# Third layer of a three-layer network: compressed heads as one block-diagonal step, a compression product with the keys held still, modulation rows without GpSimd

**Trace summary.** The page is one execution under the profiler, slowest core; times in us unless marked ns, Lnnn a source line. Parts: engine busy times, 40 slices in busy tenths (PEclk is TensorE's granted clock), DMA queues, the critical chain, the costliest instruction groups (busy, mean ns, idle before and its releaser), DMA issues.

```text
span 1164.5 us, 16285 instructions
## 1 busy us (share of the span) xinstructions
PE 1062.4 (91%) x6622; PEld 947.4 (81%) x6622; DVE 696.5 (60%) x1299; ACT 450.0 (39%) x716; POOL 72.1 (6%) x80
## 2 busy tenths in 40 slices
PE   6999869999999999869999999779979968999997
PEld 5877659999887887659999987677767758999985
DVE  2656576777647456566777755592765455555543
ACT  3445333333332455323333334332454344333331
POOL 5100010000001100010000000360000000000000
PEclk9999989999999999998999999886997797999999
DMA  8643039998754643028988753641410025666550
GB/s 260 220 133 109 1 106 283 262 265 276 250 180 120 196 163 109 1 72 256 284 256 268 274 182 102 177 143 63 143 40 1 1 73 135 184 184 185 181 181 36
DMA packets 191274, 185.06 MB, mean 159 GB/s; under 512 B 7098, under 2 KB 160853, under 8 KB 191200
## 3 DMA queue, kind: packets, MB, share of 16 engines
q1 hardware_dynamic: 188288, 175.85, 49.1%
q0 software_dynamic: 2768, 7.84, 2.3%
q10 hardware_dynamic: 144, 0.33, 0.1%
HBM read 182.94 MB, written 1.06 MB: 158 GB/s over the span
## 4 chain that ended last, share of the span: by engine, by line
PE 79%; DVE 13%; ACT 4%; issue 2%; POOL 1%; DMA 1%; SPq 0%; POOLq 0%; DVEq 0%; ACTq 0%
PE ps L951 14%; PE ps L992 11%; PE ps L993 11%; PE ps L994 11%; PE ps L1290 5%; PE ps L929 4%; PE ps L1039 4%; PE ps L930 4%; PE ps L931 4%; DVE wl L1624 3%; PE ps L1053 2%; ACT wh L1401 1%; DVE probs L1841 1%; POOL rs L2216 1%; PE ps L1244 1%
## 5 line engine op out<-in xcount | busy, mean ns | idle before, releaser
L1624 DVE TENSOR_TENSOR wl<-raw,wh 128x2048 fp32r<-128x2048 f32 (+5 forms) x147 | 319.8, 2178 | 220.4 <-ACT wh L1401 220.2
L1401 ACT ACTIVATE wh<-raw 128x2048 fp32r<-128x2048 f32 (+5 forms) x147 | 268.1, 1824 | 458.7 <-PE ps L994 248.2
L992 PE MATMUL ps<-xh,wh 128*128 128x256 f32 x1056 | 303.4, 287 | 3.3 <-DVE xl L1642 2.0
L993 PE MATMUL ps<-xl,wh 128*128 128x256 f32 x1056 | 302.2, 286 | 0.0
L994 PE MATMUL ps<-xh,wl 128*128 128x256 f32 x1056 | 302.2, 286 | 0.0
L992 PEld LDWEIGHTS ps<-xh,wh 128*128 128x128 f32 x1056 | 206.5, 196 | 4.4 <-issue 4.4
L993 PEld LDWEIGHTS ps<-xl,wh 128*128 128x128 f32 x1056 | 206.4, 195 | 0.0
L994 PEld LDWEIGHTS ps<-xh,wl 128*128 128x128 f32 x1056 | 206.3, 195 | 0.0
L929 PE MATMUL ps<-wh,xh 128*128 128x384 f32 (+5 forms) x288 | 109.9, 382 | 16.0 <-DVE xl L1636 6.5
L1425 ACT ACTIVATE probs<-probs,nmx 128x256 f32<-128x256 f32 (+2 forms) x144 | 62.0, 431 | 109.7 <-DVE nmx L1844 109.7
L930 PE MATMUL ps<-wl,xh 128*128 128x384 f32 (+5 forms) x288 | 103.2, 358 | 0.0
(11 more groups left out here) (247 smaller groups left out, 1274.5 us busy)
## 6 DMA issues: line engine op xcount, KB each, us to landing
raw<-in_w_down SPq DMA_DIRECT2D x33, 1024.0 KB, 5.0
adaw<-in_w_ada SPq DMA_DIRECT2D x24, 1024.0 KB, 7.3
raw<-in_w_gate SPq DMA_DIRECT2D x44, 512.0 KB, 4.3
raw<-in_w_up SPq DMA_DIRECT2D x44, 512.0 KB, 5.7
raw<-in_w_gate_up SPq DMA_DIRECT2D x44, 512.0 KB, 5.1
raw<-in_w_in SPq DMA_DIRECT2D x12, 768.0 KB, 4.7
raw<-in_w_in SPq DMA_DIRECT2D x8, 1024.0 KB, 5.2
raw<-in_w_o SPq DMA_DIRECT2D x8, 1024.0 KB, 5.0
```

Of the source, the lines that this page charges most:

```text
L992: mm(o, a[:, v, k, :], xh[:, k, :], start=k == 0, stop=False)
L993: mm(o, a[:, v, k, :], xl[:, k, :], start=False, stop=False)
L1401: me.go(activation(wh[:, m % NW, 0:n], raw[:, ITEM[item] % NRAW, 0:n], ACT.Copy), wh_ready)
L1624: me.go(V.tensor_tensor(wl[:, m % NW, 0:n], raw[:, ITEM[item] % NRAW, 0:n], wh[:, m % NW, 0:n].bitcast(F32), ALU.subtract), wl_ready)
```

**Starting point.**

| what | value |
|---|---|
| median of three runs | 1167.42 us (1166.64 to 1168.0) |
| the profiled execution | 1166.33 us, span 1164.5 us |
| busy over the span | PE 91%, PEld 81%, VectorE 60%, ScalarE 39%, GpSimd 6% |
| chain that ended last, by engine | PE 79%, DVE 13%, ACT 4%, issue 2%, POOL 1%, DMA 1% |
| mean granted TensorE clock | 0.949 |

**Task.**

```python
def _compress(k, pe, w1, b1, w2, b2):
    ...
    blocks = k[:, idx] + pe[:, None, :]                  # 15 blocks of 32 tokens, 16 apart
    flat = jnp.transpose(blocks, (0, 3, 1, 2, 4)).reshape(b, g, n_cmp, CMP_LEN * dh)
    hid = jax.nn.gelu(flat @ w1 + b1)                    # 2048 -> 128
    return hid @ w2 + b2                                 # 128 -> 64

def _nsa_group(...):
    ...
    kc = _compress(_rope(k_cmp.reshape(b, s, g_, dh), cos, sin), cmp_pe[0], ...)
    vc = _compress(v_cmp.reshape(b, s, g_, dh), cmp_pe[1], ...)
    mask_c = cmp_end[None, :] <= tpos[:, None]
    p_c = _masked_softmax(jnp.einsum('bsgrd,bgnd->bgrsn', qg, kc) * scale, mask_c)
    o_cmp = jnp.einsum('bgrsn,bgnd->bsgrd', p_c.astype(vc.dtype), vc).reshape(b, s, NSA_HEADS, dh)
    ...
    o = gt[:, :, 0] * o_cmp + gt[:, :, 1] * o_s + gt[:, :, 2] * o_w
    return o.reshape(b, s, NSA_HEADS * dh)

def second_block(x, c, ...):
    mod = (c_act @ w_ada[l] + b_ada[l])[:, None, :]
    sh_m, sc_m, ga_m, sh_f, sc_f, ga_f = jnp.split(mod, 6, axis=-1)
    h = _rms_norm(x, g_pre_mix[l]) * (1.0 + sc_m) + sh_m
    y = _hybrid_mixer(h, ...)          # the heads above, and eight heads ("dsa") over the top 64 keys of an index
    x = x + ga_m * _rms_norm(y, g_post_mix[l])
    h = _rms_norm(x, g_pre_ffn[l]) * (1.0 + sc_f) + sh_f
    x = x + ga_f * _rms_norm(_swiglu(h, ...), g_post_ffn[l])
```

**Modification.** The eight compressed jobs leave the list of jobs. In their place come one step of scores (`cmpS`, at job 7: for each of four pairs of heads and each half of the tokens one product of both heads' queries with a block-diagonal tile of keys, 32 columns; one softmax over all eight heads on VectorE, and one exponent on ScalarE), one of transposes (`cmpT`, at job 9) and one of values (`cmpV`, at job 12: for each half of the tokens one product with a block-diagonal tile of values, 512 columns). The branches for `cmp` in the functions of the jobs go.
The compression holds 33 key columns still (15 blocks and a gap, twice, and the column of the position term) and moves 128 columns of the weights past them, 32 times; the result is copied and transposed (`cmp1T`). GpSimd's sums for the position term become two copies of 16 columns.
The gain rows come from products of a broadcast column of the modulation, held still, with the identity; GpSimd's scaled identities go. The stages of the top keys (`top`) move closer together, the `dsa` jobs come 8 places earlier in the list, and the small weights of the compression move to another buffer.

```diff
     put("cmpvalid", tok >= 31)
+    put("cmpblock", (p // 32 == np.arange(8)[None] % 4) & (p // 16 % 2 == np.arange(8)[None] // 4))
     put("biasscale", np.where(p < A_H, 1 / SC_A, 1 / SC_B))
...
     for h in range(8):
-        out.append(Job("cmp", (h % 4, 64 * (h // 4)), None, 64, ("cmp", 0), SC_A, ("vcmp", h // 4), h, 2, h == 7))
-    for h in range(8):
-        out.append(Job("dsa", (4 + h // 2, 64 * (h % 2)), (8 + h // 2, 64 * (h % 2)), 64, ("dsa", 0), SC_A, ("vd", h), h, 3, h == 7))
+        out.append(Job("dsa", (4 + h // 2, 64 * (h % 2)), (8 + h // 2, 64 * (h % 2)), 64, ("dsa", 0), SC_A, ("vd", h), h, 2, h == 7))
     return out
 JOBS = {L: jobs_of(L) for L in range(3)}
 JOB0 = {0: 0, 1: len(JOBS[0]), 2: 2 * len(JOBS[0])}
-OBANK = {0: {0: 6, 1: 2, 2: 6}, 1: {0: 6, 1: 2, 2: 6}, 2: {0: 6, 1: 2, 2: 6, 3: 2}}
+OBANK = {0: {0: 6, 1: 2, 2: 6}, 1: {0: 6, 1: 2, 2: 6}, 2: {0: 6, 1: 2, 2: 2, 3: 6}}
+SUMS_AT = {0: {0: 0, 1: 1, 2: 0}, 1: {0: 0, 1: 1, 2: 0}, 2: {0: 0, 1: 1, 2: 0, 3: 2}}
 YBANK = {0: (0, 1, 2, 3), 1: (0, 1, 2, 3), 2: (0, 1, 6, 7)}
...
     win(3, 1, 0)
-    add(("wl", "win", 3, 0), ("cmp1",))
+    add(("wl", "win", 3, 0), ("cmp1", 0))
     win(3, 1, 1)
-    add(("wh", "win", 3, 1), ("lg", 6), ("lg", 7), ("gelu",), ("kd",), ("vd",), ("gates",))
+    add(("wh", "win", 3, 1), ("lg", 6), ("lg", 7), ("cmp1", 1), ("kd",), ("vd",))
     win(4, 0, 0)
-    add(("wl", "win", 3, 1), ("window_rope",))
+    add(("wl", "win", 3, 1), ("cmp1T",), ("gelu",), ("gates",), ("window_rope",))
     win(4, 0, 1)
...
     add(("nT", 2), ("nT", 3))
-    for k in range(6, 35):
+    for k in range(6, 27):
         job(k)
-        if k in (6, 8, 10, 12, 14, 16):
-            add(("top", k // 2))
+        if k in (6, 7, 8, 11, 13, 15):
+            add(("top", {6: 3, 7: 4, 8: 5, 11: 6, 13: 7, 15: 8}[k]))
+        if k == 7:
+            add(("cmpS",))
+        if k == 9:
+            add(("cmpT",))
         if k == 10:
             add(("out", 0, 0), ("out", 0, 1))
+        if k == 12:
+            add(("cmpV",))
         if k == 18:
             add(("out", 1, 0), ("out", 1, 1))
         if k == 19:
             add(("out", 1, 2), ("out", 1, 3))
-        if k == 26:
-            add(("out", 2, 0), ("out", 2, 1))
-        if k == 27:
-            add(("out", 2, 2), ("out", 2, 3))
-        if k == 28:
+        if k == 20:
+            add(("out", 3, 0), ("out", 3, 1))
+        if k == 21:
+            add(("out", 3, 2), ("out", 3, 3))
+        if k == 22:
             add(("ht", 0, 0), ("ht", 0, 1))
-        if k in (30, 31, 32, 33):
-            add(("wo", k - 30, 0))
-    add(("out", 3, 0), ("out", 3, 1), ("wo", 0, 1), ("wo", 1, 1), ("ht", 1, 0), ("ht", 1, 1), ("wh", "wo", 0), ("wl", "wo", 0))
+        if k in (24, 25):
+            add(("wo", 2 * k - 48, 0), ("wo", 2 * k - 47, 0))
+    add(("out", 2, 0), ("out", 2, 1), ("wo", 0, 1), ("wo", 1, 1), ("ht", 1, 0), ("ht", 1, 1), ("wh", "wo", 0), ("wl", "wo", 0))
     return out
...
         dup = cbuf[:, :, 1024:1536]
-        w_uk, w_c2, w_uv = ut[:, 19:21, :], ut[:, 20, 128:256], cT[:, 1:3, :]
-        w_uk = w_uk.rearrange("p a n -> p (a n)")[:, 0:384]
+        vblk = spare[:, 0:512].rearrange("p (h d) -> p h d", h=8)
+        cprobs, cpT = spare[:, 512:768], spare[:, 768:1024]
+        hidT = spare[0:33, 1024:1280]
+        vrep = spare[:, 1280:1344]
+        w_uk, w_c2, w_uv = spare[:, 2048:2432], spare[:, 2432:2560], cT[:, 1:3, :]
         w_uv = w_uv.rearrange("p a n -> p (a n)")
...
                 if L == 2 and j.col == 0:
-                    for key in {"slc": (("nT", 0), ("nT", 1), ("nT", 4)), "win": (), "cmp": (("cmp2",),), "dsa": (("nT", 2), ("nT", 3), ("nT", 7), ("nT", 8))}[j.kind]:
+                    for key in {"slc": (("nT", 0), ("nT", 1), ("nT", 4)), "win": (), "dsa": (("nT", 2), ("nT", 3), ("nT", 7), ("nT", 8))}[j.kind]:
                         wait_done(pe, key)
...
-                wide = P if j.kind != "cmp" and not j.last and (j.col + 2) * HD <= 512 else HD
+                wide = P if not j.last and (j.col + 2) * HD <= 512 else HD
                 o = slice(j.col * HD, j.col * HD + wide)
                 src = pT[:, n % 2, :]
-                if j.kind == "cmp":
-                    for t in range(TT):
-                        ins = mm(ps[:, b + t, o], src[0:NCMP, t * P:(t + 1) * P], value_of(j, t), start=True, stop=True)
-                        if j.last:
-                            fill(ins, ("o", L, j.group, t))
-                else:
-                    ins = mm(ps[:, b, o], src[:, 0:P], value_of(j, 0, wide), start=True, stop=True)
-                    if j.last:
-                        fill(ins, ("o", L, j.group, 0))
-                    mm(ps[:, b + 1, o], src[:, P:S], value_of(j, 0, wide), start=True, stop=False)
-                    ins = mm(ps[:, b + 1, o], src[:, S:384], value_of(j, 1, wide), start=False, stop=True)
-                    if j.last:
-                        fill(ins, ("o", L, j.group, 1))
+                ins = mm(ps[:, b, o], src[:, 0:P], value_of(j, 0, wide), start=True, stop=True)
+                if j.last:
+                    fill(ins, ("o", L, j.group, 0))
+                mm(ps[:, b + 1, o], src[:, P:S], value_of(j, 0, wide), start=True, stop=False)
+                ins = mm(ps[:, b + 1, o], src[:, S:384], value_of(j, 1, wide), start=False, stop=True)
+                if j.last:
+                    fill(ins, ("o", L, j.group, 1))
...
+                pe.wait_ge(ev("mod"), 1)
                 for v in range(2):
-                    pe.wait_ge(ev("diag", v), 1)
                     for h in range(2):
                         b = claim(("G", v, h))
                         for c in range(4):
-                            o = (4 * h + c) * P
-                            ins = mm(ps[:, b, c * P:(c + 1) * P], ones[:, :], spare[:, D * v + o:D * v + o + P], start=True, stop=True)
+                            k = 4 * h + c
+                            ins = mm(ps[:, b, c * P:(c + 1) * P], aff[:, 2 + v, k:k + 1].broadcast_to([P, P]), ident, start=True, stop=True)
                         fill(ins, ("G", v, h))
...
-            def compress_hidden():
-
-                wait_done(pe, ("nT", 5))
-                wait_done(pe, ("nT", 6))
-                b = claim(("cmp1",))
+            def compress_hidden(v):
+
+                wait_done(pe, ("nT", 5 + v))
+                pe.wait_ge(ev("pe_columns"), 1)
+                pe.wait_ge(s_w1[v], 32)
+                b = claim(("cmp1",)) if v == 0 else U.bank["cmp1",]
+                for c in range(16):
+                    a = S * (15 + 3 * v) + 2 * c
+                    keys = ut[:, :, :].rearrange("p s n -> p (s n)")[:, a:a + 16 * 32 + 1:16]
+                    ins = mm(ps[0:33, b, P * v:P * v + P], keys, w1[v][:, c // 8, P * (c % 8):P * (c % 8) + P], start=c == 0, stop=c == 15)
+                if v:
+                    fill(ins, ("cmp1",))
+
+            def turn_hidden():
+
+                wait_done(pe, ("cmp1",))
+                b = claim(("cmp1T",))
                 for v in range(2):
-                    pe.wait_ge(s_w1[v], 32)
-                    for c in range(16):
-                        keys = ut[:, 15 + 2 * v:17 + 2 * v, 2 * c:2 * c + 16 * (NCMP - 1) + 1:16]
-                        w = w1[v][:, c // 8, P * (c % 8):P * (c % 8) + P]
-                        mm(ps[:, b, 32 * v:32 * v + 30].rearrange("p (g n) -> p g n", g=2), w, keys, start=c == 0, stop=c == 15)
-                for v in range(2):
-                    pe.wait_ge(ev("pe_sum"), v + 1)
-                    ins = mm(ps[:, b, 32 * v + 30:32 * v + 31], spare[:, v * P:(v + 1) * P], ones[:, 0:1], start=True, stop=True)
-                fill(ins, ("cmp1",))
+                    ins = nc.tensor.transpose(ps[:, b, 64 * v:64 * v + 33], hidT[:, P * v:P * v + P], ident[0:33, 0:33])
+                fill(ins, ("cmp1T",))
...
                     mm(ps[64 * g:64 * g + 64, b, 0:NCMP], w_c2[:, 0:64], hid[:, 3, NCMP * g:NCMP * (g + 1)], start=True, stop=True)
-                for g in range(2):
-                    ins = mm(ps[0:NCMP, b, 64 + 64 * g:128 + 64 * g], hid[:, 3, 30 + NCMP * g:30 + NCMP * (g + 1)], w_c2[:, 64:128], start=True, stop=True)
-                fill(ins, ("cmp2",))
+                fill(mm(ps[:, b, 64:128], hidx[:, :], w_c2[:, 64:128], start=True, stop=True), ("cmp2",))
+
+            def compressed_scores():
+
+                wait_done(pe, ("nT", 0))
+                wait_done(pe, ("nT", 1))
+                wait_done(pe, ("cmp2",))
+                b = claim(("sc",))
+                for t in range(TT):
+                    for r in range(4):
+                        o = P * t + 32 * r
+                        ins = mm(ps[:, b, o:o + 32], ut[:, r, t * P:(t + 1) * P], kblk[:, :], start=True, stop=True)
+                fill(ins, ("sc",))
+
+            def turn_compressed_probs():
+
+                pe.wait_ge(ev("cmp_probs"), 1)
+                b = claim(("cpt",))
+                for t in range(TT):
```

(162 more changed lines are left out.)

5 lines of the change are left out of this document (removed).

**After the run.** Faster: a run takes 2.5% less time than it did.

The changed kernel takes 1137.8 us (median of four runs, 1137.21 to 1138.03) where the kernel before, timed with it, takes 1167.03 us (1165.4 to 1168.0): a ratio of 0.9749, 95% interval 0.9735 to 0.9763, or 29.2 us less.

The account below looks back on a forecast made before the run. The prediction took TensorE to bound the third layer's mixer, its clock halving during narrow products. Gains of 17 + 4 + 5 + 5 + 1.5, or 32 us, less about 2 for waits, gave 30 us: 1137 us, range 1126 to 1149.

Parts of the forecast that it names:

- 2 us for waits: Third layer's mixer: about 2 us taken off the summed gain for waits on weight splits and VectorE.
- GpSimd's sums slow VectorE: Ahead of the compression: without GpSimd's sums, TensorE's wait of about 5 us should mostly go.
- The normalisation gains 1.5 us: Ahead of the third layer: with the scaled identities gone, the normalisation gains about 1.5 us.
- The compression takes 7 instead of 11 us: Compression: 32 products with the wide side moving save 4 us; if the clock stays up, work behind loses about 5 less.
- Replacing the eight compressed jobs by one batch: Attention jobs: about 20 us of jobs and 5 of low clock go, about 4 and 4 return; net about 17 us.
- The low stretch that the forecast tied to the compressed jobs: Behind the compressed jobs: the clock stays low for some 3.5 dsa jobs, which lose about 5 us.
- The way to the other side: Loop: narrow scores at job 7 pull the clock down, taking back 34 us, near 1171 us; slower had chance 0.03.

**Why the total was right, and its terms were not.**

The forecast was 1137 us; 1137.8 was measured. The main cause is that between the third layer's first transposes and its first attention job TensorE was idle for 11.3 us instead of 19.0, and ran at half clock for about 10 us instead of 37 (summed over windows of 1 us). That part took 93.3 us instead of 112.4, which is 19.1 of the 29.1 us. The other 9.3 us were won from the first job to the end of the span, called the loop here: products went, and the time at half clock fell from about 51 to 40 us, but TensorE's idle time rose from 30.1 to 35.3 us. The forecast had 13.5 us ahead of the first job, if its 2 us for waits are taken off there, and 17 in the loop. One was 5.6 too small and the other 7.7 too large; that the total came out right is luck.

- **GpSimd's sums slow VectorE, a gain of 5 us: right, too small.** With the sums of the weights on GpSimd alone put back, the first job came 8.4 us later. Two additions of 128x128 and 128x256 took 3.44 us beside GpSimd's work, as they had in the kernel before (3.38), where without it they take 0.76. The forecast counted TensorE's wait behind them (5.14 us), but not the low clock that follows the wait (0.70 on the mean of the 9 us behind it). The trace shows the small steps ending with GpSimd's instructions, not running at a lower rate: two scalings that began at 769.52 us lasted 3.71 us together, where GpSimd's pair that had begun at 769.38 lasted 3.76, and each scaling ends 0.1 us behind one of the pair. A weight split that VectorE began at 773.14 us, 0.08 ahead of GpSimd's next instruction, took 1.80 us, as it does without GpSimd's work. The Trainium skill, "SBUF — State Buffer", section "SBUF: two separate sides", says that the two engines share a pair of ports as an exclusive lock, held for a whole instruction, against VectorE's steps with two inputs in SBUF or in a two-port mode. The trace agrees.
- **The normalisation gains 1.5 us from the scaled identities' absence: right.** It takes 0.75 us in the changed kernel, and 2.38 with the identities scaled by GpSimd again; at the first job 1.1 us of that were left.
- **The compression takes 7 instead of 11 us because its wide side now moves, and the clock stays up behind it, 9 us together: right in size, wrong in cause.** From the product's start to the first job the changed kernel takes 35.2 us, the kernel before 45.7, so 10.4 us less. GpSimd's sums alone have no share in that: with them put back it took 35.4. But with the 128x128 weights held still again and 33 columns moving, each half took 3.66 and 3.77 us, with the keys held still 3.71: the shape changes nothing in the product's own time, and the first job came only 1.8 us later. The order counts for more: the new one splits the product in two halves with ordinary products between them. With the halves in one stretch again (weights still, no work on GpSimd) the clock went from 1.00 to 0.50 within it, the 64 records took 9.69 us, and the first job came another 4.4 us later; the GELU stands earlier in that order too, as in the kernel before. The 11 us of the kernel before are then read as about 7 us of work at a mean clock of 0.62. I had read the lower clock as a consequence of narrow products that the new shape would cure; both shapes keep the clock in pieces of 3.7 us. Whether the keys held still would keep it in one stretch was not tried.
- **The parts do not add up alone.** Undone one by one, they cost 8.4, 1.1, 1.8 and 4.4 us ahead of the jobs, 15.7 of 19.1. The other 3.4 were not isolated. They have the size of a further piece at half clock: the kernel before has 27 us more of it ahead of the first job than the changed one, the sums alone bring 7 and the halves in one stretch with the weights held still 14, and the 7 us left over cost about half (an estimate). In the kernel before the wait and the narrow products stand together, and the product took 11.16 us instead of 9.69; that this is the reason is argued, not shown.
- **Replacing the eight compressed jobs by one batch (a step of scores, one of transposes, one of values) is worth 17 us: wrong, it is 9.4.** The forecast took 20 us off for the jobs and 5 for the low clock behind them, and put 4 back for the batch's products and 4 for VectorE and waits. With the compressed heads as eight jobs again, at their old place and with the old order of the loop, and the new compression and gain rows kept, the loop took 329.3 us instead of 319.9. The batch's price was sized well: without compressed heads at all the loop was 8.0 us shorter. The low stretch that the forecast tied to the compressed jobs was there, too: with the eight jobs back the clock was at half from about 874 to 905 us. The step that failed is that the loop would then run at full clock. In the changed kernel the clock is at half from about 853 to 867 us, after TensorE had been idle for 1.97 us: three jobs and the batch's values take 14.2 us there (852.86 to 867.03), where three jobs at about 2.1 us and the values at half of their 3.57 us would be about 8, an estimate. So some 6 us were lost in a stretch that had no counterpart at half clock in the kernel before, whose loop was at 1.00 from 857 to 887 us.
- **The way to the other side: the batch's narrow scores would pull the clock down for the rest of the loop.** They did not: their 16 records took 1.94 us, and the clock was 1.00 through them and until the wait behind. And without the batch the loop had a stretch at half clock too, 867 to 886 us, after a wait of 2.15 us for VectorE. So both of these falls come behind a wait of TensorE, one for a copy of the batch's probabilities, one for VectorE's work on the outputs. But no run took such a wait away alone, and not every wait brings a fall: in the changed kernel a wait of 2.04 us ahead of 881.67 us left the clock at 1.00, and with the weights held still and the halves apart the same wait, of 2.05 us, was followed by 0.50. The Trainium skill, "TensorE: Matmul & The Clock Gate", section "What's actually happening", says that the clock is set by how busy TensorE has been of late. The falls behind waits agree with that; but in the compression in one stretch the records show TensorE busy for 4.00 of 4.00 us at 0.50, so busy time as the profile counts it does not tell.

What stays open: with the scaled identities back on GpSimd the loop took 325.5 us, 5.6 more, with one low stretch of 38 us instead of two shorter ones, though the work in the loop is the same, and TensorE's wait ahead of it (1.80 us) too. The changed kernel had 319.9 us in two traces. Which small shift decides whether the clock falls behind a wait, and how long it stays low, was not settled, and the loop of 325.5 us was read in one trace. The closer stages of the top keys and the earlier `dsa` jobs were not tried apart from the batch.

**What to carry to other kernels.**

Sum a stage on the clock that its trace grants, and for what a change removes ask which of the low stretches goes with it and which wait will bring the next one; here the loop got one back. Here a long run of narrow products was better broken up by wide ones than reshaped. And take work off GpSimd where VectorE has small steps on the chain: 21 us of it made the first attention job 8.4 us later, though GpSimd was busy for 6% of the span.

**What was not expected of the hardware.**

- A float32 product with a 128x128 side held still and 33 columns moving, and one with 33 columns held still and 128 moving, took the same time at full clock, 0.11 to 0.12 us per record (3.66 and 3.77 against 3.71 us for 32).
- TensorE's clock fell to 0.50 within a stretch in which its records fill every window (2.00 of 2.00 us, then 4.00 of 4.00), in the compression as 64 records of 33 columns in a row. With the eight compressed jobs back the records filled 28.00 of 28 us at 0.50.
- One stretch at half clock lasted 38 us with busy shares of 71% to 100% in its windows.
